# Cross attention's output stage: the sum of squares of every second residual tile on ScalarE in place of VectorE

### Which function is being tuned?

```python
def rms_norm(x, g):
    y = xf * lax.rsqrt(jnp.mean(xf * xf, axis=-1, keepdims=True) + NORM_EPS)
    return (y * g.astype(jnp.float32)).astype(x.dtype)
...
        y = cross_attention(n, mem_n, w_ca_q[l], w_ca_kv[l], w_ca_out[l])   # ends in o @ w_out, 512 -> 2048
        h = h + rms_norm(y, ca_post_g[l])
        n = rms_norm(h, ffn_pre_g[l])
        y = swiglu(n, w_ffn_gate[l], w_ffn_up[l], w_ffn_down[l])
```

### Which lines change?

For the odd tiles (1, 3, ..., 15) VectorE's `stats` goes, with its squaring L1147. A new `sq2` on ScalarE does the same over the whole tile with one Square and accumulated sum, ahead of `n2` of the same tile and behind `s1` of the next one. VectorE makes the variance of an odd tile behind `tr1` of the tile before it, when ScalarE's sum is there. Even tiles stay as they are.

```diff
+        def sq2(t):
+
+            act.wait_ge(*S.dh.at(("y2", t)))
+            act.wait_ge(*S.ps.at(("n2", t - 2, 1) if t > 1 else ("n1", 14 + t, 1)))
+            if t >= 3:
+                act.wait_ge(*S.rs.at(("n2", t - 3)))
+            act.activation(NB[t % 2][:], RES4[t % 4], AF.Square, accum_out=SM[4 + t % 3][:, 0:1]).then_inc(
+                *S.asq.one(("n2", t)))
...
             if t + 2 < NT:
                 s1("y2", t + 2)
             if t + 1 < NT:
+                if t % 2 == 0:
+                    sq2(t + 1)
                 n2(t + 1)
...
         def ch2(t):
             residual("y2", t, RES4[t % 4], S.hin[t % 4].at(t))
-            stats(("n2", t), t, RES4[t % 4], ("n2", t - 2, 1) if t > 1 else ("n1", 14 + t, 1))
+            if t % 2 == 0:
+                stats(("n2", t), t, RES4[t % 4], ("n2", t - 2, 1) if t > 1 else ("n1", 14 + t, 1))
...
             if t + 1 < NT:
                 ch2(t + 1)
             tr1("n2", t, 3)
+            if t % 2 == 0:
+                v.wait_ge(*S.asq.at(("n2", t + 1)))
+                var_of(("n2", t + 1), SM[4 + (t + 1) % 3], D)
```

### What did one profiled run look like?

The page is one execution under the profiler, slowest core; times in us unless marked ns, Lnnn a source line. Parts: engine busy times, 40 slices in busy tenths (PEclk is TensorE's granted clock), DMA queues, the critical chain, the costliest instruction groups (busy, mean ns, idle before and its releaser), DMA issues.

```text
span 4135.2 us, 52548 instructions; the slowest of 8 cores (4122.5 to 4135.2 us)
## 1 busy us (share of the span) xinstructions
PE 3738.9 (90%) x20360; PEld 1821.6 (44%) x20360; DVE 1185.2 (29%) x1501; ACT 811.8 (20%) x1498; POOL 582.7 (14%) x721
## 2 busy tenths in 40 slices
PE   5999998999999983996555999999999999997998
PEld 2444445666654432443132444444444444443443
DVE  3633114455532220772883000000000000000333
ACT  4511112444431110331352000000000000000111
POOL 1202221000012220110011212211221121100000
PEclk9999999999999996998777999999999999998999
DMA  7225565131147769444155565445544557587554
GB/s 164 87 31 98 90 89 57 17 32 18 15 67 115 115 116 143 178 174 92 72 193 87 80 88 60 58 53 60 60 55 55 60 60 159 194 220 185 200 215 164
DMA packets 447392, 421.39 MB, mean 102 GB/s; under 512 B 341552, under 2 KB 398384, under 8 KB 425776
## 3 DMA queue, kind: packets, MB, share of 16 engines
q0 software_dynamic: 413568, 239.11, 38.9%
q1 hardware_dynamic: 33584, 178.93, 13.1%
HBM read 443.16 MB, written 106.95 MB: 133 GB/s over the span
## 4 chain that ended last, share of the span: by engine, by line
PE 81%; DVE 6%; DMA 6%; issue 2%; another core or an unknown queue 1%; ACT 1%; POOL 1%; DVEq 0%; ACTq 0%; POOLq 0%; SPq 0%
PE ps L624 29%; PE ps L635 13%; PE ps L367 10%; PE ps L526 5%; PE ps L361 5%; PE ps L394 4%; PE ps L402 3%; PE ps L335 3%; DMA RA<-HIDT 2%; PE ps L442 1%; PE ps L573 1%; DVE st L1175 1%; PE ps L426 1%; DMA RB<-w_in 1%
## 5 line engine op out<-in xcount | busy, mean ns | idle before, releaser
L624 PE MATMUL ps<-RB,wslot 128*128 128x512 bf16 x5632 | 1217.6, 379 | 20.6 <-DMA wslot<-w_fu 20.6
L624 PEld LDWEIGHTS ps<-RB,wslot 128*128 128x128 bf16 x5632 | 551.5, 98 | 686.5 <-issue 23.4
L367 PE MATMUL ps<-RA,wslot 128*128 128x512 bf16 x2048 | 462.9, 379 | 0.0
L1198 DVE TENSOR_TENSOR stb<-st,ps 128x512 bf16<-128x512 f32 x176 | 121.1, 688 | 1116.5 <-PE ps L624 1116.5
L837 ACT ACTIVATE st<-ps 128x512 f32<-128x512 f32 x176 | 105.1, 597 | 1103.0 <-PE ps L624 1103.0
L367 PEld LDWEIGHTS ps<-RA,wslot 128*128 128x128 bf16 x2048 | 200.4, 98 | 241.9 <-issue 0.5
L1383 POOL DMA_DIRECT2D HIDT<-stb x176 | 133.8, 760 | 1003.8 <-DVE stb L1198 1003.8
L361 PE MATMUL ps<-RB,wslot 128*128 128x512 bf16 x1024 | 243.5, 381 | 0.0
L526 PE MATMUL ps<-RA,wslot 128*128 128x512 bf16 x1024 | 225.6, 382 | 6.4 <-DMA wslot<-MG 6.4
L736 ACT ACTIVATE stb<-ps 128x512 bf16<-128x512 f32 (+1 forms) x320 | 169.5, 534 | 225.0 <-PE ps L431 102.2
L635 PE MATMUL ps<-RB,RA 128*128 128x512 bf16 x704 | 163.6, 394 | 40.8 <-DMA RB<-w_fd 33.0
(11 more groups left out here) (187 smaller groups left out, 3826.8 us busy)
## 6 DMA issues: line engine op xcount, KB each, us to landing
RA<-HIDT SPq DMA_DIRECT2D x24, 1408.0 KB, 6.6
RB<-HIDT SPq DMA_DIRECT2D x24, 1408.0 KB, 7.1
xt<-x SPq DMA_DIRECT2D x32, 1024.0 KB, 5.6
H<-xt POOLq DMA_DIRECT2D x24, 1024.0 KB, 4.2
xt<-H SPq DMA_DIRECT2D x24, 1024.0 KB, 5.9
wslot<-w_in POOLq DMA_DIRECT2D x47, 512.0 KB, 11.3
wslot<-w_fg POOLq DMA_DIRECT2D x44, 512.0 KB, 8.3
wslot<-w_fu POOLq DMA_DIRECT2D x44, 512.0 KB, 10.3
```

The lines of the kernel that those rows point to most:

```text
L367: ins = pe.matmul(p[:], wg_[:, kc, :], ra(kc, tg * TG, TG), start=kc == 0, stop=kc == KC - 1)
L624: ins = pe.matmul(p[:], w_[:, kc, :], rb(kc, tg * TG, TG), start=kc == 0, stop=kc == KC - 1)
L1198: v.tensor_tensor(SB[i % 3][:], ST[i % 3][:], PS[bank[("fu", j, tg)]][:], ALU.mult).then_inc(*read_out(("fu", j, tg)))
```

### How long did it take before?

| what | value |
|---|---|
| median of 3 runs | 4142.97 us |
| the three runs | 4142.97, 4147.7, 4131.1 us |
| the profiled execution: its own time | 4136.69 us |
| its span on the slowest core (core 1) | 4135.2 us |
| spans of the eight cores | 4122.5 to 4135.2 us |
| mean granted TensorE clock | 0.957 to 0.959 of full speed |
| busy on core 1: TensorE, VectorE, ScalarE, GpSimd | 3738.9, 1185.2, 811.8, 582.7 us |

### What was expected?

VectorE's order was taken to bound the output stage; 6 x 2.37 + 1.7 + 0.3 = 16.2 us saved gave 4120.5 to 4126.8 us by baseline, taken as 4125 us. Forecast's own range 4112 to 4138, all cases 4109 to 4143 us.

### Faster or slower?

Run time stayed within half a per cent, down by 0.45%.

| | before | changed |
|---|---|---|
| median of the 14 runs of each | 4148.09 us | 4125.66 us |
| ratio of the undisturbed runs | | 0.9955, 95% interval 0.9941 to 0.9970 |
| profiled execution, own time | 4136.69 us | 4131.92 us |
| its spans, eight cores | 4122.5 to 4135.2 us | 4096.5 to 4130.3 us |

The medians above also hold disturbed runs and the ratio doesn't, so the ratio is what counts: 0.45% faster, some 19 us with an interval from 12 to 24. That is just inside the forecast of "within 0.5%", on the faster side. The forecast of the time was 4125 us.

The account below looks back on a forecast made before the run.

Parts of the forecast that it names:

- Removed and moved in an odd step: 2.37 us: Odd tiles 3 to 13: squaring off VectorE, variance moved behind the previous tile's tr1; 2.37 us saved each.
- The Square covered, with nothing to spare: Odd tiles: ScalarE's Square allows the variance at 2074.05, VectorE is free at 2074.07; wait 0 to 0.4 us, taken as 0.
- Tile 1: 1.7 us: Tile 1: VectorE waits 0.7 us for the Square behind s1 of tile 2; 1.7 us saved.
- Tile 15: 0.3 us: Last tile: variance comes at 2206.60 instead of 2206.91, since the weights' issue waits for it; 0.3 us saved.
- The sum: 16.2 us up to the weights' issue: Output stage: 6 x 2.37 + 1.7 + 0.3 = 16.2 us saved; 13.4 with waits of 0.4 us in every odd tile.
- ScalarE and TensorE keep up: Output stage, pair of tiles at 19.6 us: ScalarE busy 14.6 us, 75%; TensorE 18.7 us even at its lower clock.
- The first L624 at about 2216 us: Feed-forward network's first matmul in the changed kernel's trace: about 2216 us where it was 2232.6.
- table load: Rival: the Square needs a function table load, 1.28 us in odd tiles, leaving 7 us saved; chance 0.02.
- bound by something else: Rival: in the output stage transfers or TensorE's products take the time back, leaving 0 to 5 us; chance 0.05.
- slower: Rival: Square queued behind a late s1 on ScalarE; at 7 us late the kernel is 24 us slower; chance 0.04.
- exposed: Rival: VectorE waits for the Square; 1 us per odd tile leaves 9 us, 2.37 us leaves nothing; chance 0.12.
- More than forecast: Rival: higher granted clock in the feed-forward network or less disturbance between cores gains 21 us or more; chance 0.05.

Follow-up runs that it names:

- e3: Changed kernel with odd tiles squared on VectorE again, only the variance still moved; ratio to the kernel before 1.0005, first to sixteenth row sum 162.81 us.
- e2: Changed kernel with the new Square done twice in a row on every odd tile; ratio to the kernel before 0.9991, first to sixteenth row sum 162.31 us.
- e1: Changed kernel with the odd tiles' sum of squares left out on both engines; ratio to the kernel before 0.9942, first to sixteenth row sum 145.68 us.
- e4: Changed kernel with all sixteen tiles squared on ScalarE, in the plain order; ratio to the kernel before 0.9932, first to sixteenth row sum 143.18 us.
- e5: Changed kernel with all tiles squared on ScalarE, a quarter of the next s1 before n2; ratio to before 0.9862, first to sixteenth row sum 129.80 us.
- e6: Changed kernel with the feed-forward network's first weights loaded early into the other slot; ratio to the kernel before 0.9866, first L624 160.96 us after first row sum.

### Why the prediction held, and where it missed

- **VectorE's order is the stage's path.** Shown: what left it and what was put in as a stop both went into the stage whole. Seven squarings of 2.3 us, less the stop of 0.96 us in tile 1, make 15.1 us, and from e3 to the changed kernel it was 15.2; e2's seven stops of 2.1 us make 14.7 us, and it was 14.7.
- **Removed and moved in an odd step: 2.37 us.** Measured 10.98 - 8.51 - 0.11 = 2.36 us. The Square took 1.91 us for 1.89 and 2.11 us up to the variance, the very figure of the earlier trace rows; the start behind the add took 0.21 us for 0.16. With the steps of e3 the figure falls into its parts: 10.78 - 8.51 = 2.27 us from the squaring that left VectorE, 0.20 us from the new order and 0.11 us taken back by the double root.
- **The Square covered, with nothing to spare.** Shown from both sides: leaving it out (e1) gives 0.15 us for a pair of steps, doubling it (e2) costs all of 2.1 us. I had taken a wait of 0.
- **Tile 1: 1.7 us.** Its step went from 11.10 to 9.55 us, and the double root behind it takes 0.12: 1.4 us. VectorE stopped for 0.96 us where I had 0.7. I had let the Square start at s1's end; it started 0.20 us later, for which the trace names nothing but s1.
- **Tile 15: 0.3 us.** Measured 9.59 - 9.31 = 0.28 us.
- **The sum: 16.2 us up to the weights' issue.** Measured 16.2 + 0.3 = 16.4 us. That this comes so near is in part luck, as two misses cancel. Tile 1 gave 0.3 us less. And thirteen steps of the kernel before took 143.53 us, 0.8 more than 13 x 10.98. I had that mean, 11.04 us, in front of me, but counted with one clean step. The rest is two stops of about 0.35 us, in the steps of tiles 7 and 13 on all eight cores (the 0.52 us ahead of L1147 at 2182.53, where it is 0.17 otherwise, is one). The changed kernel's thirteen steps have 129.0 - 6 x 8.51 - 7 x 11.10 = 0.2 us of it, so 0.6 us went that I hadn't forecast: 6 x 2.36 + 1.4 + 0.6 = 16.2. What these stops are stays open.
- **ScalarE and TensorE keep up.** ScalarE's share was 74% for 75% forecast; TensorE was idle 43% of the stage.
- **No table load.** In the changed kernel from 2000 to 2240 us the one ACT_TABLE_LOAD on ScalarE is the one of the network's Silu, and the Square follows Identity without one. The rule of the Trainium skill ("ScalarE: Activation LUTs", What ACT_TABLE_LOAD costs) prices a switch to another set. The trace agrees as far as it goes: the load for the Silu takes 1.28 us, and ahead of the Square there is none.
- **The first L624 at about 2216 us.** It came at 2223.84. The time was given from the span's start, and this core entered the stage 5.6 us later than the one of the trace before. Its weights also took 26.7 us from issue to L624, for 24.7. From the stage's first row sum it is 183.7 us for 198.1 on these two cores, and 16.8 us less on the mean of eight. The forecast should have been given from the stage's start.
- **The time.** 4125 forecast, 4125.66 the median of all runs. Agreement to 1 us is luck: the two medians in the table differ by 22.4 us, the ratio gives 19 us and the traces 16.8, and only the last is resolved well enough to be held against a sum of 16.2. "Within 0.5%" holds for the ratio of 0.9955, but the interval, 0.9941 to 0.9970, reaches past the bound of 0.995, so it was a near thing.

The rivals "table load", "bound by something else" and "slower" are ruled out by the same rows, and of "exposed" there is no more than the 2.0 us of e1. "More than forecast" is not seen in the traces either.

### What carries over to other kernels?

Before moving work to another engine, lay the receiving engine's instruction beside what stays on the path in the same step, with its signal times: here 2.1 us fitted beside 2.3 us and cost 0.15, and a second one cost its full length. A receiving engine's busy share doesn't tell when it turns into the bound; its own loop with its waits does (e4), and filling that wait with the next tile's work gave three times what moving the other eight squares gave by itself (13.4 us from e4 to e5, 4.5 from the changed kernel to e4). Look also at what the stage's last instruction releases: 18 to 20 us lay in a weight transfer that waited for a slot next to one that was free (e6).

### What did the runs show of the hardware?

In this stage, an instruction on VectorE that waits by a signal for the one before it, where that one has 2048 elements a partition, starts 0.17 us after its recorded end. One that doesn't starts about 0.08 us before it (2075.88 against 2075.96 in the changed kernel, 2066.65 against 2066.73 in e3). Putting an independent instruction between two dependent ones saved 0.20 us in an odd step (e3: 10.78 us for 10.98). The prediction had the stop of 0.17 us in its sum; the expectation of e3 had left it out.
